# Shared down products moved behind the first expert's, and down weights loaded in 8 KB pieces, in a two-layer mixture-of-experts step

## The edit

The down weights of an expert are read with rows 2p and 2p + 1 in partition p, so that one partition's part is one piece of 8 KB instead of two of 4 KB. To match, a gate or up product takes every second hidden column (even ones for one half, odd ones for the other) instead of 128 neighbouring ones. The shared expert's down products move from the end of the routing stage to just behind the first expert's down product. Their weights move to a place that the token rows held before, so their load waits for those rows to be stored, and is counted on the semaphore of the router's loads (renamed); the first eviction of an expert's results waits for the shared products. The spare expert's down weights are issued behind the load of expert 4 instead of ahead of it.

```diff
@@ -1173,10 +1173,11 @@
         tk.at[0] = KT * TOK
         sgS, hsS = tk(2, TOK), tk(2, TOK)
         sh_w = [arena[:, tk.at[0]:tk.at[0] + THIRD], shT.rearrange("p k t -> p (k t)")[:, 0:THIRD],
-                arena[:, tk.at[0] + THIRD:tk.at[0] + 2 * THIRD]]
+                arena[:, tk.at[0] + 2 * THIRD:tk.at[0] + 3 * THIRD]]
         xg = [tk(D) for _ in range(2)]
         xgT = [tk(KT, P) for _ in range(2)]
         hrow = arena[:, tk.at[0]:tk.at[0] + TT * D].rearrange("p (t n) -> p t n", t=TT)
+        assert tk.at[0] == KT * TOK + 2 * 2 * TOK + 2 * THIRD
         ysb = [tk(D) for _ in range(2)]
         sg = [tk(P) for _ in range(2)]
         hm = [tk(P) for _ in range(2)]
@@ -1218,7 +1219,7 @@
         hrow_d = [nc.dram_tensor(f"h_rows{l}", (TOK, D), F32, kind="Internal").ap() for l in range(2)]
 
 
-        PER = dict(route_w=32, logits=1, hrow_T=3, hrow_sb=3, route_exp=1, sh_gu=1, mask=1, place=1,
+        PER = dict(moe_in=48, logits=1, hrow_T=3, hrow_sb=3, route_exp=1, sh_gu=1, mask=1, place=1,
                    sh_h=1, nch=1, base=1, places=1, QR_T=1, OV=1,
                    over_T=1, sh_silu=1, hrow_out=48, acc=1, lists=7, sel=7, sel_used=7, sh_acc=1)
 
@@ -1235,13 +1236,11 @@
             wg, wu, wd = (ins[f"moe_w_{x}"][l][e] if isinstance(e, int) else ins[f"moe_w_{x}"][l][ds(e, 1)].rearrange("a k n -> (a k) n")
                           for x in ("gate", "up", "down"))
             return [wg.rearrange("(p k) n -> p (k n)", k=KT), wu.rearrange("(p k) n -> p (k n)", k=KT),
-                    wd.rearrange("(k p) n -> p k n", p=P)]
+                    wd.rearrange("(p k) n -> p (k n)", k=2)]
 
         def load_expert(s, e, l, sem, thirds=range(3)):
             for t in thirds:
                 dst, src = ring[:, s, t, :], expert_w(l, e)[t]
-                if t == 2:
-                    dst = dst.rearrange("p (k n) -> p k n", k=2)
                 sp.dma_start(dst, src).then_inc(sem, 16)
 
         def sp_router(l):
@@ -1249,8 +1248,8 @@
                 sp.wait_ge(S("mix_in"), 2)
             else:
                 sp.wait_ge(S("mod_fold"), 3)
-            sp.dma_start(wr, ins["moe_w_router"][l].rearrange("(k p) e -> p k e", p=P)).then_inc(S("route_w"), 16)
-            sp.dma_start(rb, ins["moe_router_bias"][l:l + 1, :].broadcast_to([P, NE])).then_inc(S("route_w"), 16)
+            sp.dma_start(wr, ins["moe_w_router"][l].rearrange("(k p) e -> p k e", p=P)).then_inc(S("moe_in"), 16)
+            sp.dma_start(rb, ins["moe_router_bias"][l:l + 1, :].broadcast_to([P, NE])).then_inc(S("moe_in"), 16)
 
         def sp_shared(l, thirds=range(3)):
 
@@ -1263,10 +1262,12 @@
                     sp.wait_ge(S("kv_out"), 96)
             if 1 in thirds:
                 sp.wait_ge(S("mix_out"), KT * (l + 1))
+            if 2 in thirds:
+                sp.wait_ge(S("hrow_out"), PER["hrow_out"] * l + 48)
             for t in thirds:
                 src = ins[("shared_w_gate", "shared_w_up", "shared_w_down")[t]][l]
                 k = 2 if t == 2 else KT
-                sp.dma_start(sh_w[t].rearrange("p (k n) -> p k n", k=k), src.rearrange("(k p) n -> p k n", p=P)).then_inc(M(l, "extra_loaded1"), 16)
+                sp.dma_start(sh_w[t].rearrange("p (k n) -> p k n", k=k), src.rearrange("(k p) n -> p k n", p=P)).then_inc(M(l, "extra_loaded1") if t < 2 else S("moe_in"), 16)
 
         def sp_expert_first(l, u):
             s, n = it_ex[l][u]
@@ -1277,7 +1278,7 @@
 
             sp.wait_ge(S("sh_acc"), l + 1)
             for kk in range(2):
-                sp.dma_start(spare_down[kk], expert_w(l, SPARE)[2][:, kk, :]).then_inc(M(l, "extra_loaded0"), 16)
+                sp.dma_start(spare_down[kk], expert_w(l, SPARE)[2][:, kk * D:kk * D + D]).then_inc(M(l, "extra_loaded0"), 16)
 
         def sp_spare_in(l, t):
 
@@ -1292,6 +1293,8 @@
             for i in range(1, 3):
                 for u in range(WS):
                     load(i, u)
+                    if i == 1 and u == 0:
+                        sp_spare_down(l)
             if l:
                 sp.wait_ge(S("lists"), PER["lists"] * l + 7)
                 sp_final_weight()
@@ -1333,7 +1336,7 @@
             else:
                 item_ready(pe, it_ada[1][0])
                 pe_ada_sum(1, 0, NEXT_SUM, between=lambda: pe_norm_spread(1))
-            pe.wait_ge(S("route_w"), PER["route_w"] * l + 32)
+            pe.wait_ge(S("moe_in"), PER["moe_in"] * l + 32)
             for k in range(KT):
                 pe_chunk(2 * l + 1, k)
                 m = pe.matmul(PS[0:NE, 7, 192:192 + TOK], wr[:, k, :], hT[:, k, 0:TOK], start=(k == 0), stop=(k == KT - 1))
@@ -1354,8 +1357,6 @@
             m.then_inc(S("route_pe"), 1)
             turn_h(1)
             turn_h(2)
-            wd2 = sh_w[2].rearrange("p (k n) -> p k n", k=2)
-
             def shared_in(t, j, ks=range(KT)):
                 for k in ks:
                     m = pe.matmul(PS[:, 4 + 2 * t + j, 0:TOK], sh_w[t].rearrange("p (k n) -> p k n", k=KT)[:, k, j * P:(j + 1) * P], hT[:, k, 0:TOK], start=(k == 0), stop=(k == KT - 1))
@@ -1364,7 +1365,7 @@
                 item_ready(pe, it_ada[1][1])
                 pe_ada_sum(1, 1, NEXT_SUM)
             pe.wait_ge(S("hrow_sb"), PER["hrow_sb"] * l + 3)
-            pe.wait_ge(M(l, "extra_loaded1"), 48)
+            pe.wait_ge(M(l, "extra_loaded1"), 32)
             shared_in(0, 0)
             shared_in(0, 1).then_inc(S("route_pe"), 1)
 
@@ -1400,20 +1401,26 @@
             pe.wait_ge(S("lists"), PER["lists"] * l + 1)
             if l == 0:
                 pe_ada_turn(4, 4)
+            if l == 0:
+                pe.wait_ge(S("mod_T"), 5)
+            pe.matmul(PS[:, 4, 256:466].rearrange("p (a n) -> p a n", a=2), K["ident"], hT[:, 0:2, TOK:TOK + 105], start=True, stop=True, skip_group_check=True)
+            route_dve(pe, l, "OV")
+
+        def pe_shared_out(l):
+
+            wd2 = sh_w[2].rearrange("p (k n) -> p k n", k=2)
+            pe.wait_ge(S("moe_in"), PER["moe_in"] * (l + 1))
             for kk in range(2):
                 for T in range(2):
                     for j in range(2):
                         pe.matmul(PS[:, 2 * T + j, :], hsS[:, kk, T * P:(T + 1) * P], wd2[:, kk, 512 * j:512 * j + 512],
                                   start=(kk == 0), stop=(kk == 1), skip_group_check=True)
-            if l == 0:
-                pe.wait_ge(S("mod_T"), 5)
-            pe.matmul(PS[:, 4, 256:466].rearrange("p (a n) -> p a n", a=2), K["ident"], hT[:, 0:2, TOK:TOK + 105], start=True, stop=True, skip_group_check=True)
+            pe.wait_ge(S("lists"), PER["lists"] * l + 2)
             for kk in range(2):
                 for j in range(4):
                     m = pe.matmul(PS[32 * j:32 * j + DEC, 4, 0:256], hsS[:, kk, SEQ:TOK], wd2[:, kk, 256 * j:256 * j + 256],
                                   start=(kk == 0), stop=(kk == 1), skip_group_check=True)
             m.then_inc(S("sh_acc"), 1)
-            route_dve(pe, l, "OV")
 
         def pe_over(l):
 
@@ -1528,11 +1535,11 @@
                     for g in range(2):
                         for half in range(2):
                             m = pe.matmul(PS[64 * half:64 * half + 64, 5, P * g:P * g + P], rows[:, k, CAP * b:CAP * b + CAP],
-                                          gu[g][:, k, half * P:(half + 1) * P], start=(k == 0 and g == 0), stop=(k == KT - 1), skip_group_check=True)
+                                          gu[g][:, k, half::2], start=(k == 0 and g == 0), stop=(k == KT - 1), skip_group_check=True)
                     continue
                 for half in range(2):
                     m = pe.matmul(PS[64 * half:64 * half + 64, 5, 0:256].rearrange("p (g n) -> p g n", g=2), rows[:, k, CAP * b:CAP * b + CAP],
-                                  gu[:, :, k, half * P:(half + 1) * P], start=(k == 0), stop=(k == KT - 1), skip_group_check=True)
+                                  gu[:, :, k, half::2], start=(k == 0), stop=(k == KT - 1), skip_group_check=True)
             m.then_inc(M(l, "gu"), 1)
             if isinstance(n, int):
                 pe_between(l, n)
@@ -1569,6 +1576,8 @@
                     m = pe.matmul(PS[64 * j:64 * j + 64, 7, :], hTt[b][:, kk * CAP:(kk + 1) * CAP],
                                   wd[kk][:, 512 * j:512 * j + 512], start=(kk == 0), stop=(kk == 1), skip_group_check=True)
             m.then_inc(M(l, "y"), 1)
+            if isinstance(n, int) and n == 0:
+                pe_shared_out(l)
 
         apart = 2
 
@@ -1595,7 +1604,7 @@
             def body(i, n, h2, u, over):
                 s, first = it_ex[l][u]
                 if over:
-                    pe_body(l, i, n, h2, u, over_slot(l, u), M(l, f"extra_loaded{u}"), i * 48 + (96 if u else 112), over)
+                    pe_body(l, i, n, h2, u, over_slot(l, u), M(l, f"extra_loaded{u}"), i * 48 + (80 if u else 112), over)
                 elif isinstance(n, int) and n == SPARE:
                     pe_body(l, i, n, h2, u, None, M(l, "extra_loaded0"), 64, over)
```

(10 more changed lines are left out.)

## The program it belongs to

```python
def swiglu(x, w_g, w_u, w_d):
    return (jax.nn.silu(x @ w_g) * (x @ w_u)) @ w_d

def moe_ffn(h, w_router, router_bias, w_gate, w_up, w_down, ws_gate, ws_up, ws_down):
    ...                       # eidx, wsel: the 8 experts of each token and their weights
    y = routed_experts(x, eidx, wsel, w_gate, w_up, w_down) + swiglu(x, ws_gate, ws_up, ws_down)
    return y.reshape(shp)

# per layer: moe_w_gate, moe_w_up (64, 1024, 256); moe_w_down (64, 256, 1024)
#            shared_w_gate, shared_w_up (1024, 256); shared_w_down (256, 1024)
```

## The kernel as it stood

| | before |
|---|---|
| time, median of 3 runs | 1603.37 us (1600.12 to 1604.24) |
| the profiled execution's own time | 1602.58 us |
| its span in the profile | 1600.5 us |
| TensorE matmuls busy | 1501.1 us, 94% |
| VectorE, ScalarE, GpSimd busy | 35%, 27%, 10% |
| gate and up matmuls, L1534 | 4224, 380 ns each, 482.8 us |
| down matmuls, L1569 | 1056, 607 ns each, 256.9 us |
| DMA moved | 553.21 MB in 132328 packets, 93862 of them under 8 KB |
| chain that ended last, by engine | PE 64%, DMA 27% |

### Profiler output for the unedited kernel

How to read it: one execution, slowest core, us unless ns; L and a number is a source line. 1 busy time by engine, 2 the same in 40 slices (tenths; PEclk the granted TensorE clock), 3 DMA queues, 4 the chain that set the end, 5 groups by cost and what they waited for, 6 DMA issues and landing times.

```text
span 1600.5 us, 28409 instructions
## 1 busy us (share of the span) xinstructions
PE 1501.1 (94%) x10878; PEld 956.3 (60%) x10878; DVE 567.3 (35%) x1705; ACT 436.3 (27%) x975; POOL 160.3 (10%) x212
## 2 busy tenths in 40 slices
PE   5999999999999999899999989989999999999997
PEld 2678676655555555556577767756555555555564
DVE  4224555622222222222237972466222222222223
ACT  1211121233222222223232153312332222222233
POOL 0001301001000101010010061010110101010000
PEclk9999999999999999999999999999999999999999
DMA  9796779999999999999595656749999999999991
GB/s 369 308 359 216 256 289 382 396 404 417 416 417 416 417 416 416 416 416 410 198 334 111 177 174 224 294 174 386 411 417 416 417 417 416 416 417 416 416 405 56
DMA packets 132328, 553.21 MB, mean 346 GB/s; under 512 B 19535, under 2 KB 36893, under 8 KB 93862
## 3 DMA queue, kind: packets, MB, share of 16 engines
q1 hardware_dynamic: 113778, 514.28, 81.1%
q0 software_dynamic: 15472, 35.02, 6.1%
q10 hardware_dynamic: 3012, 3.00, 0.6%
HBM read 563.19 MB, written 8.96 MB: 357 GB/s over the span
## 4 chain that ended last, share of the span: by engine, by line
PE 64%; DMA 27%; DVE 4%; ACT 2%; issue 1%; SPq 1%; ACTq 1%; DVEq 0%
DMA ring<-in_moe_w_down 27%; PE PS L1534 17%; PE PS L1569 9%; PE PS L784 6%; PE PS L1481 5%; PE PS L944 4%; PE PS L1473 3%; PE PS L471 2%; PE PS L2109 2%; PE PS L2105 2%; PE PS L1361 1%; SPq L1245 1%; PE PS L1488 1%; PE PS L2161 1%; PE PS L1406 1%
## 5 line engine op out<-in xcount | busy, mean ns | idle before, releaser
L1534 PE MATMUL PS<-ring,arena 128*64 128x256 f32 x4224 | 482.8, 380 | 42.8 <-DMA ring<-in_moe_w_down 31.6
L1534 PEld LDWEIGHTS PS<-ring,arena 128*64 128x64 f32 x4224 | 337.4, 137 | 229.6 <-issue 134.5
L1569 PE MATMUL PS<-ring,arena 128*64 128x512 f32 x1056 | 256.9, 607 | 2.6 <-ACT arena L1873 1.9
L1774 DVE TENSOR_TENSOR arena<-arena,PS 128x128 f32<-128x128 f32 x134 | 38.5, 287 | 501.9 <-ACT arena L1856 501.9
L1868 ACT COPY arena<-PS 64x512 f32<-64x512 f32 x134 | 77.4, 578 | 290.7 <-PE PS L1569 290.7
L1481 PE MATMUL PS<-y_parts,oh_pair 128*128 128x512 f32 x520 | 153.8, 417 | 0.0
L1760 DVE TENSOR_SCALAR y_parts<-arena 128x512 fp32r<-128x512 f32 x130 | 62.8, 483 | 250.1 <-ACT arena L1869 250.1
L1569 PEld LDWEIGHTS PS<-ring,arena 128*64 128x64 f32 x1056 | 65.2, 136 | 130.5 <-issue 79.9
L1856 ACT ACTIVATE arena<-PS 128x128 f32<-128x128 f32 x134 | 37.1, 277 | 358.9 <-PE PS L1534 354.2
L1889 POOL COPY arena<-arena 128x1 int32 (+1 forms) x71 | 24.7, 347 | 928.6 <-PE PS L1473 876.5
L1481 PEld LDWEIGHTS PS<-y_parts,oh_pair 128*128 128x128 f32 x520 | 87.8, 188 | 32.9 <-issue 21.5
(11 more groups left out here) (550 smaller groups left out, 1400.1 us busy)
## 6 DMA issues: line engine op xcount, KB each, us to landing
ring<-in_moe_w_gate SPq DMA_DIRECT2D x132, 1024.0 KB, 14.5
ring<-in_moe_w_up SPq DMA_DIRECT2D x132, 1024.0 KB, 17.3
ring<-in_moe_w_down SPq DMA_DIRECT2D x132, 1024.0 KB, 22.6
ring<-in_w_ada SPq DMA_DIRECT2D x36, 1024.0 KB, 11.7
ring<-in_gla_w_in SPq DMA_DIRECT2D x8, 1152.0 KB, 19.5
ring<-in_w_ada SPq DMA_DIRECT2D x8, 1152.0 KB, 8.8
ring<-in_dsa_w_in SPq DMA_DIRECT2D x6, 1024.0 KB, 13.3
arena<-in_state_gla POOLq DMA_DIRECT2D x8, 512.0 KB, 8.6
```

Source lines behind the costliest of these rows:

```text
L1534: m = pe.matmul(PS[64 * half:64 * half + 64, 5, 0:256].rearrange("p (g n) -> p g n", g=2), rows[:, k, CAP * b:CAP * b + CAP], gu[:, :, k, ...
L1569: m = pe.matmul(PS[64 * j:64 * j + 64, 7, :], hTt[b][:, kk * CAP:(kk + 1) * CAP], wd[kk][:, 512 * j:512 * j + 512], start=(kk == 0), stop= ...
```

## Expected

Weight transfers were taken to bound the two expert stages, with the DMA engines saturated. From 1603.4 us, 7 us for larger pieces and 2 us for the earlier start, 9 together, gave 1594 us; range 1577 to 1604.

## Measured

The edit hardly moved the run time (+0.48%).

The kernel became slower: 1611.03 us in the median of 9 runs (1608.15 to 1613.17) against 1603.41 us of 10 runs of the kernel before, a ratio of 1.0048 with a 95% interval of 1.0038 to 1.0059. The profiled execution took 1609.11 us, its span 1607.0 us.

What follows compares the result with a forecast made beforehand.

Steps and rivals of the forecast that it cites:

- the larger pieces: Expert stages' weight stream: 4 KB down pieces become 8 KB, 128 packets fewer of about 560 per expert, saving 7 us.
- the earlier first expert: Start of both expert stages: the DMA gains one load's early start, then idles again; 2 us for both stages.
- the strided reads: Gate and up products of each expert: reading every second column should change nothing, as the products have slack.
- leave the path to the first expert: Ahead of the first expert: shared down products, 6.87 us plus 0.98 us for the samples, no longer delay its start.
- ends when it did: Second expert: the shared down products come back right behind the first, so its end stays unchanged.
- 0.59 us to spare: Expert stages: TensorE needs 7.28 us an expert, the weight transfers 7.87 us, leaving TensorE this reserve.
- the way to slower that the prediction named: Gate and up products lengthen by 0.86 us, TensorE binds over some 120 experts, about 32 us, 1635 us; slower: 0.10.
- 14 ns for each packet saved: Weight queue: packet cost if packet count made all the difference; 41 fewer per MB would save 1.5%, 13 us.

## Review

### Why the prediction was wrong

The forecast was 1594 us, faster, from 7 us for the larger pieces and 2 us for the earlier first expert, with nothing for the strided reads, and slower had a chance of 0.10; measured were 1611 us. The main cause is the new place of the shared down products: with it alone, nothing strided and the pieces as before, the kernel took 1617.4 us, ratio 1.0080, some 13 us more than before (15.0 by the medians), and with all of the change but that the time was the old one (ratio 0.9993). The later loads of the shared and spare down weights came with the move, and no run has them apart; the account of the second expert's start, below, closes without them.

**The step that failed: the shared products "leave the path to the first expert" and the second expert "ends when it did".** They took 6.87 and 0.98 us, and the prediction moved these along the chain as if nothing lay beneath. In the chain before they covered work of VectorE, which prepares the lists of the experts' tokens in the same time, some 6 us from the end of the shared expert's activation (1055.56 to 1061.43 us in the changed kernel). Without them TensorE waits for VectorE, 2.00 us in the first layer and 4.04 us in the second (start, us, operation of the changed kernel; the idle time ahead of it and what ended it stand in brackets):

```profile
259.99 0.62 PE L1406 MATMUL PS<-hT,cst 128*128 128x210 f32 x2 [2.00 <-DVE modT L512]
...
1061.56 1.09 PE L1480 MATMUL PS<-cst,arena 128*128 128x128 f32 x4 [4.04 <-DVE arena L1722]
```

The first expert of the second layer so starts 2.95 us earlier, not 7.85. The products are then paid in full behind the first expert. The chain before showed only who was last. What lay beneath is in the timeline of VectorE (start, us, operation), here of the kernel before in the second layer, where the shared products ran from 1056.23 to 1064.43 us:

```profile
1054.62 0.70 DVE L1699 TENSOR_TENSOR arena<-arena,PS 128x528 f32<-128x528 f32 x1 [3.19 <-ACT arena L1846]
...
1059.48 0.55 DVE L1712 COPY arena<-PS 64x384 f32<-64x384 f32 x1
1059.96 0.54 DVE L1713 COPY arena<-PS 64x384 f32<-64x384 f32 x1
```

The last copy (L1713) ends at 1060.50 us, 3.9 us before the shared products did: without them it is what the first expert waits for.

**The clock was left out.** With the wait TensorE's granted clock falls: 0.55 over the 10 us from 1060 us on, so mostly at the lower level (1.2 GHz, the upper one is 2.4), with TensorE idle for 4.04 us up to 1061.56 us; in the kernel before it was 1.00 at that place. The first expert's gate and up products took 6.60 us instead of 3.67. In the first layer they took 6.49 us behind the wait of 2.00 us, with 0.66 granted from 260 to 270 us. With extra matmuls in the wait, which left 0.28 us of it in the first layer and 0.62 us in the second, they took 3.85 and 5.22 us, and the time was 1605.1 us, ratio 1.0028 instead of 1.0048; by the start of the 66th expert, near the end of a layer's stage, this gave back 4.4 of the 8.6 us that both layers had lost. The Trainium skill's page "TensorE: Matmul & The Clock Gate", in "What's actually happening", has a gate that passes half or all of the 2.4 GHz by how busy TensorE was; the trace agrees, with 6.60 us mostly at the low level beside 3.85.

The second layer's account closes: 2.95 us earlier, 2.93 us more in the first expert's gate and up products, 8.04 us of shared products and 0.13 us by which the modelled ends of products overlap less make the second expert 8.15 us late. In the first layer 5.65 us earlier and 2.82, 8.04 and 0.13 us more make 5.34. In the meantime the DMA waits for a slot: from 20 to 40 us behind the end of the second layer's shared gate and up products it moved 252 GB/s, before 341, and for a stage bound by its weight stream that is lost time.

**The strided reads cost what the pieces gained.** The term was set to zero because TensorE had 0.59 us to spare for each expert. With reads of every second column an expert's gate and up products took 3.62 us instead of 3.45, 5% more. In the steady stretch that is mostly covered. But from about the 6th to the 20th expert of a layer, and in the last six of the second layer, the weights are found loaded, and there TensorE sets the pace: from the 10th to the 20th one expert followed another every 7.28 us before and every 7.45 us with strided reads. With strided reads in the first layer only, instead of in both, the second layer's experts started 3.1 us earlier at the 20th, 1.2 at the 25th, where the weights bind again, 2.4 at the 60th and 3.4 at the 66th. So more than half of the loss of the first twenty comes back. What remains at the 25th goes with a weight stream that ran slower while TensorE set the pace: from 20 to 100 us behind the shared gate and up products it moved 383 GB/s without strided reads and 376 GB/s with them. That slots come free later is the likely reason; no run shows it by itself. The failed step is to read the reserve from the steady stretch for the whole stage; the way to slower that the prediction named (products a quarter longer, so that TensorE binds, 32 us) had the right mechanism with the wrong size and place. The Trainium skill's page "SBUF — State Buffer", in "Door 1: The DMA port swizzle", says that reads which fall twice into one line of 16 bytes go at full bandwidth, which would make a step of two float32 free; the measured 3.62 us against 3.45 differ from that, and the measurement decides.

**The pieces were sized rightly.** 7 us were forecast, half of what 14 ns for each packet saved would give. The stream rose from 416 to 420 GB/s. Where pieces of 8 KB went with neighbouring columns, the 66th expert started 3.6 us earlier than before in the first layer and, in another run, 2.7 in the second, 6.3 us together. The queue's engine time for a MB fell from 39.0 to 38.5 us with 41 packets fewer, which comes to 13 ns a packet; that half of it is seen in the time was a guess that came out.

What stays open: the parts don't add up. By the ratios the move alone costs 13 us and the pieces with strided reads alone save 1; together they should cost 12, and measured were 8. That gap of 4 us is no larger than the noise, as the move alone has 4 runs and an interval of 9 to 17 us. But the traces have it too: up to the 66th expert the pieces with strided reads save 4.5 us in the first layer and 3.7 in the second behind the late start, and in the old order they save 0.1 and lose 0.7. Of these differences, 4.3 and 4.4 us, 4.2 and 2.7 stand by the 28th expert, so most arises in the first part of a stage. No run here separates why.

### What to carry to other kernels

Before work is moved off the critical chain, look at what the other engines do beneath it: what it covered becomes the chain, and the moved work is paid again where it lands. A wait that this opens on TensorE can cost a second time, through the clock of the matmuls behind it. And a reserve read from the steady stretch of a stage doesn't hold for its first and last steps, where the stock of loaded data makes another engine the limit.

### What the runs showed of the hardware

- Float32 matmuls of 128x256 whose moving operand is read with a step of two elements took 5% longer: 3.62 us instead of 3.45 for the 16 of an expert (32 records, as each counts twice in the profile).
- Pieces of 8 KB instead of 4 KB for a third of the bytes raised a saturated weight stream from 416 to 420 GB/s, 1%.
- Behind a wait of TensorE of 4.04 us the granted clock was 0.55 (the stretch of 1060 to 1070 us, which holds the wait's end), behind one of 2.00 us 0.66 (260 to 270 us); with matmuls in the whole wait of 4.04 us it stayed at 1.00, though nothing used their results.
